# Four more norms applied to the result of their first chunk, and two small moves that make room for it

**Trace summary.** How to read it: one execution, slowest core, us unless ns; L and a number is a source line. 1 busy time by engine, 2 the same in 40 slices (tenths; PEclk the granted TensorE clock), 3 DMA queues, 4 the chain that set the end, 5 groups by cost and what they waited for, 6 DMA issues and landing times.

```text
span 1327.8 us, 25664 instructions
## 1 busy us (share of the span) xinstructions
PE 1289.0 (97%) x10934; PEld 1251.6 (94%) x10934; DVE 982.6 (74%) x1233; ACT 739.9 (56%) x956; POOL 341.2 (26%) x178
## 2 busy tenths in 40 slices
PE   8998999999999999999999999999999999999997
PEld 7888999999999999999999998999999999899997
DVE  6856899976677489998658876999876877644443
ACT  6646766555665466655556655545445574655432
POOL 7100155500000135641025002773001500177200
PEclk9999999999999999999999999999999999999999
DMA  8433777775645457777354455889944554555551
GB/s 308 151 105 128 271 269 267 262 278 191 222 169 181 159 191 269 275 275 260 127 182 168 159 191 220 289 305 338 372 159 147 176 187 149 173 192 193 202 198 39
DMA packets 41297, 278.72 MB, mean 210 GB/s; under 512 B 4704, under 2 KB 5216, under 8 KB 9824
## 3 DMA queue, kind: packets, MB, share of 16 engines
q1 hardware_dynamic: 33840, 226.15, 47.7%
q10 hardware_dynamic: 7344, 50.94, 10.4%
HBM read 276.02 MB, written 1.05 MB: 209 GB/s over the span
## 4 chain that ended last, share of the span: by engine, by line
PE 78%; DVE 14%; ACT 4%; issue 3%; DMA 1%; DVEq 0%; SPq 0%; ACTq 0%
PE bank L890 21%; PE bank L892 21%; PE bank L891 21%; DVE low L1645 6%; DVE adax L2021 2%; ACT high L1236 2%; PE bank L856 2%; PE bank L868 1%; PE bank L869 1%; PE bank L870 1%; PE bank L849 1%; PE bank L850 1%; PE bank L948 1%; DMA raw<-stream 1%; PE bank L1080 1%
## 5 line engine op out<-in xcount | busy, mean ns | idle before, releaser
L1645 DVE TENSOR_TENSOR low<-raw,high 128x2048 fp32r<-128x2048 f32 (+4 forms) x222 | 495.0, 2233 | 193.1 <-ACT high L1236 192.5
L890 PE MATMUL bank<-op_high,low 128*128 128x256 f32 (+1 forms) x1896 | 532.2, 281 | 6.1 <-DVE low L1645 6.1
L891 PE MATMUL bank<-op_low,high 128*128 128x256 f32 (+1 forms) x1896 | 524.5, 277 | 0.0
L892 PE MATMUL bank<-op_high,high 128*128 128x256 f32 (+1 forms) x1896 | 524.4, 277 | 0.0
L1236 ACT ACTIVATE high<-raw 128x2048 fp32r<-128x2048 f32 (+3 forms) x223 | 407.2, 1827 | 137.4 <-PE bank L892 123.3
L890 PEld LDWEIGHTS bank<-op_high,low 128*128 128x128 f32 (+1 forms) x1896 | 354.6, 187 | 12.2 <-DVE low L1645 9.2
L891 PEld LDWEIGHTS bank<-op_low,high 128*128 128x128 f32 (+1 forms) x1896 | 354.7, 187 | 2.8 <-issue 2.2
L892 PEld LDWEIGHTS bank<-op_high,high 128*128 128x128 f32 (+1 forms) x1896 | 354.4, 187 | 0.3
L890 PE MATMUL bank<-act_high,low 128*128 128x256 f32 x864 | 238.9, 276 | 0.7 <-DVE low L1645 0.7
L892 PE MATMUL bank<-act_high,high 128*128 128x256 f32 x864 | 238.5, 276 | 0.0
L891 PE MATMUL bank<-act_low,high 128*128 128x256 f32 x864 | 238.5, 276 | 0.0
(11 more groups left out here) (342 smaller groups left out, 1853.3 us busy)
## 6 DMA issues: line engine op xcount, KB each, us to landing
raw<-stream SPq DMA_DIRECT2D x197, 1024.0 KB, 5.0
adaw<-ada ACTq DMA_DIRECT2D x28, 1024.0 KB, 6.5
adax<-ada ACTq DMA_DIRECT2D x20, 1024.0 KB, 6.7
raw<-stream SPq DMA_DIRECT2D x10, 768.0 KB, 5.5
raw<-stream SPq DMA_DIRECT2D x10, 512.0 KB, 3.5
raw<-stream SPq DMA_DIRECT2D x2, 640.0 KB, 3.9
x<-xT SPq DMA_DIRECT2D x2, 512.0 KB, 4.8
out<-h SPq DMA_DIRECT2D x4, 256.0 KB, 2.8
```

What stands on the lines that cost most here:

```text
L890: pe.matmul(o, wl[:, w], oh[:, k, :], start=one, stop=False, skip_group_check=True)
L891: pe.matmul(o, wh[:, w], ol[:, k, :], start=False, stop=False, skip_group_check=True)
L892: mm = pe.matmul(o, wh[:, w], oh[:, k, :], start=False, stop=end, skip_group_check=True)
L1645: dve.tensor_tensor(low[m % SPLIT][:, at:w], raw[m % RAW][:, at:w], high[m % SPLIT][:, at:w], ALU.subtract).then_inc(S["low_ready"], 1)
```

**Old kernel.**

| what | us |
|---|---|
| median of 3 runs (1327.27 to 1332.38) | 1331.83 |
| the profiled execution, its time | 1329.98 |
| the profiled execution, its span | 1327.8 |
| TensorE busy | 1289.0 (97%) |
| VectorE busy | 982.6 (74%) |
| ScalarE busy | 739.9 (56%) |
| start to start of products in a row (854.76 to 857.82, 27 steps) | 0.113 |
| VectorE `adax` sums, 40 of them (2 a piece), mean 1.659 | 64.9 |
| TensorE waits for a low part of weights, 817 to 985 us | 2.3, in 3 places |

**Reference program.**

```python
def rms_norm(x, g):
    xf = x.astype(jnp.float32)
    y = xf * lax.rsqrt(jnp.mean(xf * xf, axis=-1, keepdims=True) + EPS)
    return y.astype(x.dtype) * g
...
    for l in range(DEPTH):
        mod = c_act @ w_ada[l] + b_ada[l]
        sh1, sc1, g1, sh2, sc2, g2 = [m[:, None, :] for m in jnp.split(mod, N_MOD, axis=-1)]

        h = rms_norm(x, ln1_g[l]) * (1.0 + sc1) + sh1
        z = h @ w_in[l]
...
        x = x + g1 * (merged @ w_out[l])

        h2 = rms_norm(x, ln2_g[l]) * (1.0 + sc2) + sh2
        x = x + g2 * (jnp.square(jax.nn.relu(h2 @ w_ff1[l])) @ w_ff2[l])
```

**Change tried.** Norms 4, 5, 6 and 7 join norms 1 and 2. ScalarE also writes `x * gain` rounded, VectorE its low part, and the first chunk takes these as operand. The shift is two more columns of that operand, so that the first chunk has 258 columns in two banks, and VectorE multiplies by the root and adds column 256. The sum for the norm comes after the first two of eight row blocks of that chunk. The norm on the operand stays, for the second chunk on. The unused products in front of these four chunks go. The condition's weights land further up in memory, and their 20 pieces are spread over 24 chunks and not over 27.

```diff
-EARLY, TOP_WORDS = 28, 22448
+EARLY, TOP_WORDS = 28, 23160
...
+FIRST = {'up0g0': 1, 'od000': 2, 'cq0a': 4, 'fa0_0': 5, 'cq1a': 6, 'fa1_0': 7}
+SHIFTED = ('cq0a', 'fa0_0', 'cq1a', 'fa1_0')
...
+        f("line6", [P, 1144])
         adax = [f(f"adax{i}", [P, 2, D]) for i in range(2)]
         ffn2.close()
...
-        BEHIND_NORM = ("bq0", "up0v0", "od001", "up1g0", "cq0a", "fa0_0", "cq1a", "fa1_0")
+        BEHIND_NORM = ('bq0', 'up0v0', 'od001', 'up1g0', 'cq0b', 'fa0_1', 'cq1b', 'fa1_1')
...
-                held = name in ("down0_3_1",)
+                held = name in ('down0_3_1', 'down1_3_1')
...
-        ADAX_AT = [2 + 27 * i // 20 for i in range(20)]
+        ADAX_AT = [2 + 24 * i // 20 for i in range(20)]
...
+                    if name in SHIFTED:
+                        return ps[bank_of(ch, b)][:].rearrange("p a b -> p (a b)")[:, 0:TOK + 2]
...
-                    if name in BEHIND_NORM and name not in ("up0v0", "od001"):
+                    if name in BEHIND_NORM and BEHIND_NORM.index(name) not in RANK:
                         for _ in range(BUSY):
                             pe.matmul(out_of(0), wh[:, 0:P], wl[:, 0:TOK], start=True, stop=True)
...
-                        if name in FIRST and at == len(turns) // 2:
+                        if name in FIRST and at == (2 if FIRST[name] > 2 else 4):
                             sumsq((FIRST[name], 3))
...
             def high_of_gain(i, k):
-                g, _ = gain_and_shift(i)
-                return act.activation(GAIN_HIGH[i][:, k, :], x[:, k, :], ACT.Copy, scale=g[:, k:k + 1])
+                g, shift = gain_and_shift(i)
+                if shift is not None and k in ((0, 4) if i == 6 else (0,)):
+                    n = 4 if i == 6 else KB
+                    act.activation(shift_columns(GAIN_HIGH, i, k), shift[:, k:k + n].rearrange("p (a b) -> p a b", b=1)
+                                   .to_broadcast([P, n, 2]), ACT.Copy)
+                return act.activation(gain_high(i, k)[:, 0:TOK], x[:, k, :], ACT.Copy, scale=g[:, k:k + 1])
...
+                    if name in SHIFTED:
+                        outs = [ps[bank_of(ch, k)][:].rearrange("p a b -> p (a b)") for k in range(2)]
+                        for k in range(2):
+                            dve.tensor_copy(small[:, 8 + k:9 + k], outs[k][:, TOK:TOK + 1])
+                            ins = dve.tensor_tensor(first_out[:, k, :], outs[k][:, 0:TOK], rn[:], ALU.mult)
+                        link(ins)
+                        for k in range(2):
+                            ins = dve.tensor_scalar(first_out[:, k, :], first_out[:, k, :], small[:, 8 + k:9 + k], None, ALU.add)
+                        ins.then_inc(S["first_scaled"], 1)
```

More of the change, by code:

```diff
@@ L60, in add @@
         halves = name in HALVES
-        apart = halves or ncols == 160
+        apart = halves or ncols == 160 or name in SHIFTED
         c.append(dict(name=name, src=src, rows=list(rows), cols=cols, first=first, last=last, tm=tm,
@@ L301, in build @@
         third.close()
+        fifth = ExitStack()
+        sb("below_fifth", [P, 11264], F32, fifth)
+        GH4 = sb("fifth_high", [P, KB, TOK + 2], F32R, fifth)
+        GL4 = sb("fifth_low", [P, KB, TOK + 2], F32R, fifth)
+        fifth.close()
         ffn = ExitStack()
@@ L352, in build @@
         rl = [f(f"relu{i}", [P, 2, TOK]) for i in range(RELU)]
+        f("line6", [P, 1144])
         adax = [f(f"adax{i}", [P, 2, D]) for i in range(2)]
         ffn2.close()
+        seventh = ExitStack()
+        sb("below_seventh", [P, 16384], F32, seventh)
+        f = lambda n, s, d=F32R: sb(n, s, d, seventh)
+        GH6, GL6 = [f("seventh_high0", [P, 4, TOK + 2])], [f("seventh_low0", [P, 4, TOK + 2])]
+        f("line7", [P, 616], F32)
+        GH6.append(f("seventh_high1", [P, 4, TOK + 2]))
+        GL6.append(f("seventh_low1", [P, 4, TOK + 2]))
+        seventh.close()
         ps = [ctx.enter_context(nc.psum_tensor(f"bank{i}", [P, 2, TOK], F32)) for i in range(8)]
@@ L388, in build, with in_tail, gain_high, gain_low @@
         MLA_OUT = (OB, NB)
-        FIRST = {"up0g0": 1, "od000": 2}
-        GAIN_HIGH = (None, AH[:, 13:21, :], GH2)
-        GAIN_LOW = (None, AL[:, 13:21, :], GL2)
+        RANK = {i: n + 1 for n, i in enumerate(FIRST.values())}
+        def in_tail(t):
+            return t[:].rearrange("p a b -> p (a b)")[:, 22 * TOK:22 * TOK + KB * (TOK + 2)]\
+                .rearrange("p (a b) -> p a b", a=KB)
+        GAIN_HIGH = {1: AH[:, 13:21, :], 2: GH2, 3: AH[:, 13:21, :], 4: GH4, 5: in_tail(BH), 6: GH6, 7: in_tail(BH)}
+        GAIN_LOW = {1: AL[:, 13:21, :], 2: GL2, 3: AL[:, 13:21, :], 4: GL4, 5: in_tail(BL), 6: GL6, 7: in_tail(BL)}
+        def gain_high(i, k):
+            return GAIN_HIGH[i][k // 4][:, k % 4, :] if i == 6 else GAIN_HIGH[i][:, k, :]
+        def gain_low(i, k):
+            return GAIN_LOW[i][k // 4][:, k % 4, :] if i == 6 else GAIN_LOW[i][:, k, :]
+        def shift_columns(tiles, i, k):
+            return (tiles[i][k // 4] if i == 6 else tiles[i])[:, :, TOK:TOK + 2]
         first_out = h[:, 0:2, :]
-        BEHIND_NORM = ("bq0", "up0v0", "od001", "up1g0", "cq0a", "fa0_0", "cq1a", "fa1_0")
+        BEHIND_NORM = ('bq0', 'up0v0', 'od001', 'up1g0', 'cq0b', 'fa0_1', 'cq1b', 'fa1_1')
         def xg_landed(i, p):
@@ L460, in projection @@
                     st_("square", (i, pair)), st_("square_add", (i, pair))
-                    if i == 3 or pair < 3 or i in (1, 2):
+                    if i == 3 or pair < 3 or i in RANK:
                         st_("xg", (i, pair))
@@ L469, in projection @@
                     after()
-            if i >= 3:
+            if i not in RANK:
                 st_("sumsq", (i, 3))
-            if i == 2:
-                st_("low", "down0_3_1")
+            if i in (2, 4):
+                st_("low", f"down{(i - 2) // 2}_3_1")
         for p in range(4):
@@ L646, in freed_by @@
             if name in FIRST:
-                return S["first_scaled"], FIRST[name]
+                return S["first_scaled"], RANK[FIRST[name]]
             if name in ("av0", "av1"):
@@ L755, in operand_wait @@
                 if name in FIRST:
-                    return S["gain_low"], lambda k: 4 * (FIRST[name] - 1) + k // 2 + 1
+                    return S["gain_low"], lambda k: 4 * (RANK[FIRST[name]] - 1) + k // 2 + 1
                 if name == "bq0":
@@ L769, in operand_wait @@
                     return S["act_low"], lambda k: 11 * l + k // 2 + 1
-                if name.startswith("cq") and name.endswith("a"):
+                if name in ('cq0b', 'cq1b'):
                     l = int(name[2])
@@ L784, in operand_wait @@
                     return S["operand_low"], lambda k: FILLS[f"merged{name[2]}"] + k // 2 + 1
-                if name.startswith("fa") and name.endswith("_0"):
+                if name in ('fa0_1', 'fa1_1'):
                     return S["operand_low"], lambda k: FILLS[f"n{5 + 2 * int(name[2])}"] + k // 2 + 1
@@ L798, in chunk @@
                 if name in FIRST:
-                    oh, ol = GAIN_HIGH[FIRST[name]], GAIN_LOW[FIRST[name]]
+                    oh = ol = None
                 waits, seen = operand_wait(name), 0
@@ L827, in high_part_first @@
                 def high_part_first(turns):
-                    blocks = range(ncols // P)
-                    if name in BEHIND_NORM and name not in ("up0v0", "od001"):
+                    blocks = range(len(parts))
+                    if name in BEHIND_NORM and BEHIND_NORM.index(name) not in RANK:
                         for _ in range(BUSY):
@@ L845, in high_part_first @@
                             for b in blocks:
[L846 to L850, removed]
+                                o = out_of(b)
+                                w = slice((k - rows[0]) * ncols + parts[b][0], (k - rows[0]) * ncols + sum(parts[b]))
+                                one = k == turns[0] and (ch["apart"] or b % 2 == 0)
+                                xh = gain_high(FIRST[name], k) if name in FIRST else oh[:, k, :]
+                                pe.matmul(o, wl[:, w], xh, start=one, stop=False, skip_group_check=True)
+                                pe.matmul(o, wh[:, w], xh, start=False, stop=False, skip_group_check=True)
                         pe.wait_ge(waits[0], waits[1](some[-1]))
@@ L853, in high_part_first @@
                             for b in blocks:
-                                o = ps[bank_of(ch, b // 2)][:, b % 2, :]
-                                w = slice((k - rows[0]) * ncols + b * P, (k - rows[0]) * ncols + (b + 1) * P)
-                                mm = pe.matmul(o, wh[:, w], ol[:, k, :], start=False, stop=k == turns[-1],
+                                o = out_of(b)
+                                w = slice((k - rows[0]) * ncols + parts[b][0], (k - rows[0]) * ncols + sum(parts[b]))
+                                xl = gain_low(FIRST[name], k) if name in FIRST else ol[:, k, :]
```

(55 more changed lines are left out.)

**Outcome.** Run time stayed within half a per cent, down by 0.25%.

The changed kernel took 1326.72 us (median of 20 runs, 1323.63 to 1334.53), the kernel before 1330.86 us (20 runs). The ratio is 0.9975 with a 95% interval of 0.9965 to 0.9986. That is 0.25%, about 4 us, where about 11 us was forecast.

A forecast was written before the change was run, and what follows sets the result against it. The prediction took TensorE (97% busy) to bound the kernel. From 1331.8 us it took 15 us for the norms and added 3.5 us for the faster summing, giving about 1320.5 us, range 1315 to 1327.

The forecast's parts named there:

- The four norms lose about 20.5 us, read from start to start: Norms 4 to 7, before the change: TensorE loses 4.7 us at norm 4, 5.6 at norm 7, about 20.5 in all.
- Norm 2 shows what remains: TensorE stops only for the sum, 0.7 us: Norm 2, already done on its first chunk: TensorE stops only 323.38 to 324.06, so 2.8 us remain for four norms.
- Norms 5 and 7 lose another 0.9 us before the sum and 0.5 us for added parts: Behind norms 5 and 7: late last squares cost 0.9 us each, added high and low parts 0.5 us each.
- this scaling lies off the path: First chunk's result: its longer scaling was claimed to lie off the path, its bank being wanted chunks later; no cost counted.
- Saving about 15 us from the norms: Norms 4 to 7: saving of 20.5 - 2.8 - 1.8 - 1.0, about 15 us.
- One more piece in fa0 costs about 3.5 us of a possible 4.6: The sixteen fa0 chunks: twelve pieces instead of eleven add two sums, 4.6 us, of which 3.5 reach TensorE.
- TensorE already waited in the fa0 chunks: fa0 chunks, kernel before: VectorE is full, 19.93 of 20 us, and TensorE already waited there.
- The two terms can be added: Whole kernel: the norms' saving of 15 us and the faster summing's cost of 3.5 us were simply summed.
- DMA has little room: fa0 chunks: DMA is 0.90 busy and has little room.
- The other side: each of the twelve pieces costs TensorE 1.5 us, 18 us in all: fa0 chunks: full VectorE and DMA make twelve pieces cost 18 us, eating the saving; time about 1335 us.
- The sign of the forecast: Whole kernel: faster; chances 0.83 faster by over 0.5%, 0.14 within 0.5%, 0.03 slower by over 0.5%.

**Why the prediction was wrong.**

The main cause: the four norms brought 8.0 us and not the 15 that were forecast. Working on the first chunk's result takes the norm's chain (sum, root, operand, low part of weights) off the first chunk, but the chain still stands in front of the third one. From the sum of norm 4 to the start of the third chunk passed 10.91 us in the changed kernel, 10.90 us with the first chunk made cheaper (256 columns instead of 258) and 10.89 us with the sum moved two row blocks later, which put the third chunk 1.4 us later. The second cause is the stretch behind norm 5. In its sixteen chunks `fa0` VectorE sets the pace and not TensorE, so that the stretch from norm 5 to norm 6 became 1.4 us longer (183.4 to 184.8 us), although norm 5 brought 1.8 us up to its fifth chunk. With the condition's sums cut to 64 of 1024 columns in both kernels that stretch became 1.8 us shorter (180.1 to 178.4), and the whole change was worth about 7.8 us instead of about 4, which is still only half of 15.

- *The four norms lose about 20.5 us, read from start to start.* Right. The rows of norms 4 and 7 gave 4.7 and 5.6 us, and norms 5 and 6 (16.6 and 15.6 us to the third chunk) proved like 7 and 4.
- *Norm 2 shows what remains: TensorE stops only for the sum, 0.7 us.* This is the step that failed most. The reading stopped inside the first chunk. The third chunk behind norm 2 starts at 333.34 in the same trace, and TensorE waits for it:

```profile
333.34 0.39 PE L890 MATMUL bank<-op_high,low 128*128 128x256 f32 x1 [0.52 <-DVE low L1645]
```

That is 12.8 us after the last product ahead of norm 2 (320.54). Two chunks are 10.9 us and the step to the next product 0.1 us, so norm 2 loses 1.8 us and not 0.7. Norms 4 and 6 lose more, 2.3 us (13.3 us to the third chunk). Their sum comes 2.4 us after the last product ahead, as TensorE stands idle before the first product (0.56 us at norm 4), and the chain behind it takes 10.9 us on VectorE and ScalarE. The added distance between products in the first chunk (0.1206 us instead of 0.1133) costs nothing there, as the third chunk came no sooner when it was smaller. That a sooner sum would bring the third chunk sooner was not run; only the later one was. Norms 4 and 6 so saved 2.3 and 2.1 us up to the fifth chunk, where 4.0 each were forecast.
- *Norms 5 and 7 lose another 0.9 us before the sum and 0.5 us for added parts.* The direction is right, the size too small. To the third chunk 3.1 us are lost instead of the 2.1 us forecast, and the fourth chunk waits for 0.5 us more, since its high part stands on ScalarE behind the scaled first result. So the sentence that this scaling lies off the path failed too; the bank is wanted late, but the queue behind the scaling is wanted soon. They saved 1.8 us each up to the fifth chunk, where 3.5 were forecast.
- *Saving about 15 us from the norms.* The term was oversized by 7 us. The traces show 9.7 us to the third chunks, 8.2 us to the fourth and 8.0 us to the fifth. The pair with short sums measures about 7.8 us for the change with VectorE relieved.
- *One more piece in fa0 costs about 3.5 us of a possible 4.6.* The mechanism was right, the size too high: the faster pace alone (24 chunks and not 27 for the twenty pieces) made the kernel before 2.5 us slower (ratio 1.0019, 1.0009 to 1.0029), 2.0 us by its trace. In the changed kernel a pace of 26 chunks, which has the old number of pieces in fa0, took 1.3 us off the stretch from norm 5 to norm 6.
- *TensorE already waited in the fa0 chunks.* True of the stretch (2.3 us in 3 places, the first near 870 us), but not of the window that was cited for it, 840 to 860 us, where TensorE is busy for 20.00 of 20 us.
- *The two terms can be added.* This step failed too. The forecast read that VectorE was full (19.93 of 20 us) and charged it for one piece, but still credited norm 5 in full. From 840 to 910 us VectorE was busy for at least 9.9 of every 10 us in the kernel before and in the changed one, so that TensorE's arrival mattered little. With the faster pace in both, 0.6 us of norm 5's 1.8 was left at norm 6 (185.4 to 184.8 us); with the old number of pieces in fa0 in both, nothing was (183.4 and 183.5 us).
- *DMA has little room.* True as a reading, but it cost nothing here: at 0.93 to 0.98 busy with short sums TensorE had no wait in 840 to 900 us.
- *The other side: each of the twelve pieces costs TensorE 1.5 us, 18 us in all.* It did not happen. TensorE's waits in the fa0 chunks of the changed kernel, counted from start to start, are 5.9 us in all.

The sum, redone with these numbers: four norms up to the fifth chunk -8.0, the pace +2.0, norm 5's saving lost again +1.2, products further apart and the rest before norm 4 +0.9, small differences elsewhere -0.4, together -4.3 us, which is the difference of the two spans (1327.8 and 1323.5). The sign of the forecast was right. That it missed by no more owes something to luck, as the pace's cost was set 1.5 us too high.

**What to carry to other kernels.**

A chain that is taken off the first piece of work still stands in front of the second and third; follow it to the first thing that it delays now. Patterns from a place that already has the change are worth reading, but read them as far as the third and fourth piece: here the place that served as the pattern lost 1.8 us and not 0.7. Before a saving on the busiest engine is counted, look at the stretch behind it: if another engine is full there, most of the saving is waited away. Here between nothing and 0.6 us of 1.8 was left.

**What the runs showed of the hardware.**

VectorE's operations are longer where GpSimd works. In 840 to 900 us, with GpSimd busy for 40.6 of 60 us, the kernel before has these groups (count, then busy and mean ns):

```profile
L2021 DVE SCALAR_TENSOR_TENSOR adax<-adax,crow 128x1024 f32<-128x1024 f32 x16 | 30.7, 1954 | 0.0
L1645 DVE TENSOR_TENSOR low<-raw,high 128x2048 fp32r<-128x2048 f32 x11 | 30.4, 2786 | 0.0
L2030 DVE TENSOR_TENSOR mod<-mod,params 128x8 f32<-128x8 f32 x2 | 2.0, 1006 | 0.1
```

and the changed kernel has these in 606 to 640 us, where GpSimd does nothing:

```profile
L1692 DVE TENSOR_TENSOR low<-raw,high 128x2048 fp32r<-128x2048 f32 x5 | 11.4, 2290 | 4.8 <-ACT high L1276 4.8
L2083 DVE SCALAR_TENSOR_TENSOR adaw<-adaw,crow 128x1024 f32<-128x1024 f32 x6 | 7.1, 1219 | 0.0
```

A sum takes 1.95 us instead of 1.22, a low part 2.79 instead of 2.29, and an operation on eight columns 1.01 us. Even a sum over 64 columns took 1.05 us on average in 840 to 900 us of the changed kernel with short sums. One trace is enough to see that it goes with GpSimd's work. Of the 96 sums of the kernel before, the 51 during which GpSimd does nothing took 1.21 to 1.23 us, and the 9 that GpSimd's work covers for over 95% of their time took 2.30 to 2.32 us. VectorE operations with one input in a bank and one in the core's memory (`gate<-bank,params,gate`, 255 columns) took 0.47 us either way. An estimate from these rows: the 16 sums and 11 low parts in 840 to 900 us last about 17 us longer than they would at 1.22 and 2.29 us, out of 60 us in which VectorE is full. The Trainium skill, page "GPSIMD Engine Reference", section "1. Specifications", says that GpSimd shares its memory interfaces with VectorE and that they get in each other's way when a VectorE instruction has two inputs in SBUF. The trace agrees, as all three operations above are of that kind, and a sum covered by GpSimd's work took 2.31 us against 1.22. No run here took GpSimd's work away to show it by itself.

The distance between products of 256 columns is not always 0.113 us. In the changed kernel it was 0.118 us from about 606 to 650 us, at a granted clock of 1.00. The counts of products in a window show it, first the kernel before:

```profile
610.00:640.00 30.00, 30.00 (x267) 30.00 (x266) 22.69 (x25) 14.62 (x15) 0.00 (x0) 1.00 0.62 219
```

then the changed kernel:

```profile
610.00:640.00 30.00, 30.00 (x257) 30.00 (x256) 23.31 (x27) 16.54 (x21) 0.00 (x0) 1.00 0.59 209
```

Other traces have such spells in other places, the longest from 1120 us to the end in the kernel with 256 columns, whose profiled execution took 1333.84 us where its median is 1327.5. They cost 4% while they last, are not seen in the granted clock, and are a part of why executions of one kernel differ by about 10 us: the one from 1120 us on made the last stretch 6 us longer than in the changed kernel. What brings them on is open. The Trainium skill, page "TensorE: Matmul & The Clock Gate", section "Back-to-back issue gap", gives N / 2.4 + 2.5 ns for an isolated product at 2.4 GHz, and says that in a stream of weight loads and products both set the spacing. An estimate by that formula is 109 ns for 256 columns and 110 ns for 258. The traces, in which every product has a weight load, have 113, 118 and, in the first chunks of 258 columns, 120 to 121 ns, and the measurement decides.
